# Activations loaded in two column halves with weight pieces between, row squares moved between later splits, full-height transposes of the sample rows

### Which function is being tuned?

```python
D_MODEL, SEQ, DEC_SEQ, IN_WIDTH = 1024, 512, 64, 4608

def rms_norm(x, g):
    y = x * lax.rsqrt(jnp.mean(x * x, axis=-1, keepdims=True) + 1e-6)
    return y * g

def layer(h, ple, cache):                 # once for 512 prompt rows, once for 64 sample rows
    u = rms_norm(h, g_mix_pre)
    qa, ka, va, qb, kb, vb = split_projection(u, w_in)   # u @ w_in, the stage that the change touches
    oa = band_attention(...)              # 8 heads of 64, learned bias by relative distance
    ob = diff_attention(...)              # 8 heads, two softmax maps
    g_a, g_b = split(sigmoid(u @ w_gate))
    h = h + rms_norm((g_a * (oa @ w_branch_a) + g_b * (ob @ w_branch_b)) @ w_out, g_mix_post)
    f = square(relu(rms_norm(h, g_ffn_pre) @ w_up)) @ w_down
    h = h + rms_norm(f, g_ffn_post)
    return h + sigmoid(h @ w_ple_gate) * rms_norm(ple @ w_ple, g_ple)
```

### What was edited?

The 1024 features of each input tile are loaded as two DMAs of 512 features. The order of issue becomes: first half of tiles 0 and 1, weight piece 0, first half of tiles 2 to 4, weight piece 1, second halves of tiles 0 to 4, weight pieces 2 and 3, the relative bias. TensorE waits for the first halves ahead of its early transposes and for the second halves ahead of feature block 4. ScalarE's squares of the rows, which stood ahead of its splits, stand between its splits of feature blocks 3 to 6, and VectorE's means and GpSimd's roots follow them; weight pieces 2 to 5 change their places in ScalarE's program too. VectorE's preparation of the bias moves behind its third split. The sum over x_row's matmuls (in_between) comes one feature block later. The fifth tile, of 64 rows, is padded with zeros to 128 and turned with the full identity.

```diff
--- before.py
+++ after.py
@@ -274,7 +274,7 @@
         hi_done, lo_done = sem("hi_done"), sem("lo_done")
         w_used = sem("w_used")
         proj_free = [sem(f"proj_free{b}") for b in range(2)]
-        x_loaded = [sem(f"x_loaded{t}") for t in range(QB)]
+        x_loaded = [[sem(f"x_loaded{c}{t}") for t in range(QB)] for c in ("first", "second")]
         rows_loaded, lam_loaded, rel_loaded = sem("rows_loaded"), sem("lam_loaded"), sem("rel_loaded")
         band_made = sem("band_made")
         row_kept, band_kept = sem("row_kept"), [sem(f"band_kept{u}") for u in range(NA)]
@@ -285,6 +285,7 @@
         lam_ready, lam_exped = sem("lam_ready"), sem("lam_exped")
         x_squared, x_mean, x_rooted = sem("x_squared"), sem("x_mean"), sem("x_rooted")
         x_turned, x_kept = sem("x_turned"), [sem("x_kept_even"), sem("x_kept_odd")]
+        x_padded = sem("x_padded")
         x_row_ready, g_hi, g_split = sem("x_row_ready"), sem("g_hi"), sem("g_split")
         first_row_loaded = sem("first_row_loaded")
         tab_loaded = [sem(f"tab_loaded{b}") for b in range(2)]
@@ -358,12 +359,21 @@
                     "(k p) n -> p k n", p=P)
 
             sp.dma_start(gain_rows[0:8], g_mix_pre[0].rearrange("(k p) -> k p", p=P)).then_inc(first_row_loaded, 16)
-            for t in range(QB - 1):
-                sp.dma_start(x_tm[:, t], xp[P * t:P * t + P]).then_inc(x_loaded[t], 16)
-
+
+            def load_x(c, t):
+
+                cols, src = slice(c * D // 2, (c + 1) * D // 2), xs_d if t == QB - 1 else xp[P * t:P * t + P]
+                sp.dma_start(x_tm[0:rows(t), t, cols], src[:, cols]).then_inc(x_loaded[c][t], 16)
+
+
+            load_x(0, 0)
+            load_x(0, 1)
             piece(Count(0), k_half(w_in[0], 0, 2 * AW))
-            sp.dma_start(x_tm[0:SMP, QB - 1], xs_d).then_inc(x_loaded[QB - 1], 16)
-            sp.dma_start(band_sb[:, P:BW], rev[:, 0:2 * REL]).then_inc(rel_loaded, 16)
+            for t in range(2, QB):
+                load_x(0, t)
+            piece(Count(1), k_half(w_in[0], 0, AW))
+            for t in range(QB):
+                load_x(1, t)
 
             def two_tasks(p0, w, cols, done=0):
 
@@ -379,7 +389,8 @@
 
             a_cols = (2 * AW, AW, 0)
             b_cols = (3 * AW + 2 * NB * P, 3 * AW + NB * P, 3 * AW)
-            two_tasks(0, w_in[0], a_cols[0:2], done=1)
+            two_tasks(0, w_in[0], a_cols[0:2], done=2)
+            sp.dma_start(band_sb[:, P:BW], rev[:, 0:2 * REL]).then_inc(rel_loaded, 16)
             for g, at in ((g_mix_post, 8), (g_ffn_pre, 16), (g_ffn_post, 24), (g_ple, 32)):
                 sp.dma_start(gain_rows[at:at + 8], g[0].rearrange("(k p) -> k p", p=P)).then_inc(rows_loaded, 16)
             sp.dma_start(gain_rows[40:41], diff_subln).then_inc(rows_loaded, 16)
@@ -495,18 +506,15 @@
                 pool.tensor_tensor(r_x[0:n, t:t + 1], sq_x[0:n, t:t + 1], neg_half[0:n, 0:1], ALU.pow
                                    ).then_inc(x_rooted, 1)
 
-            for t in range(QB - 1):
-                root_x(t)
-            for p in range(2):
+            for p in range(RING):
                 lo_part(Count(p))
-            for p in range(2, RING):
-                lo_part(Count(p))
-            root_x(QB - 1)
 
             pool.dma_start(ck[:, :].rearrange("p (j n) -> p j n", n=P),
                            cak[:, 0:P].rearrange("(j p) n -> p j n", p=P)).then_inc(ck_loaded, 16)
             pool.dma_start(cv[:, :].rearrange("p (j n) -> p j n", n=P),
                            cav[:, 0:P].rearrange("(j p) n -> p j n", p=P)).then_inc(cv_loaded, 16)
+            for t in range(QB):
+                root_x(t)
             for u in range(2):
                 load_table(u)
 
@@ -633,14 +641,12 @@
 
 
             def square_x(t):
-                act.wait_ge(x_loaded[t], 16)
+                for c in range(2):
+                    act.wait_ge(x_loaded[c][t], 16)
                 n = rows(t)
                 act.activation(x_sq[0:n, t], x_tm[0:n, t], ACT.Square, accum_out=ss_x[0:n, t:t + 1]
                                ).then_inc(x_squared, 1)
 
-            for t in range(QB - 1):
-                square_x(t)
-
             def keep_x(j):
 
                 act.wait_ge(x_turned, j + 1)
@@ -649,14 +655,11 @@
 
             act.wait_ge(gains_ready, 1)
             for k in range(KB):
-                if k < RING:
+                if k < 2:
                     hi_part(Count(k))
-                if k % 2 and k != 3:
+                if k == 1 or k == 5:
                     keep_x(k)
-                if k == RING:
-                    square_x(QB - 1)
                 if k == KB - 1:
-                    hi_part(Count(RING))
                     hi_part(Count(RING + 1))
                 if k == 0:
 
@@ -668,6 +671,19 @@
                 act.activation(act_hi[:, k], x, ACT.Copy, scale=gcol[:, G_PRE + k:G_PRE + k + 1]).then_inc(g_hi, 1)
                 if k == 0:
                     keep_x(3)
+                if k == 3:
+                    hi_part(Count(2))
+                    hi_part(Count(3))
+                    square_x(0)
+                    square_x(1)
+                if k == 4:
+                    square_x(2)
+                if k == 5:
+                    keep_x(7)
+                    square_x(3)
+                if k == 6:
+                    square_x(QB - 1)
+                    hi_part(Count(RING))
             act.wait_ge(lam_ready, 1)
             act.activation(lam_s[:, 2:4], lam_s[:, 0:2], ACT.Exp).then_inc(lam_exped, 1)
             for n in range(2, 6):
@@ -944,6 +960,7 @@
                 return enter, leave
 
 
+            dve.memset(x_tm[SMP:P, QB - 1], 0.0).then_inc(x_padded, 1)
             for b in range(2):
                 dve.memset(q_pad[b][:, :], 0.0)
                 dve.memset(o_tm[b][SMP:P, QB - 1], 0.0)
@@ -962,11 +979,6 @@
 
                 dve.wait_ge(x_turned, j + 1)
                 dve.tensor_copy(hT[:, j], x_bank(j)[:, 0:T]).then_inc(x_kept[0], 1)
-
-            for t in range(QB - 1):
-                mean_x(t)
-            dve.wait_ge(rel_loaded, 16)
-            dve.tensor_copy(band_sb[:, 0:P], band_sb[:, P:P + 1].broadcast_to([2 * NA, P])).then_inc(band_made, 1)
 
             for k in range(KB):
                 if k % 2 == 0 and k + 2 < KB:
@@ -977,8 +989,11 @@
                                              ).then_inc(g_split, 1)
                 if k == 0:
                     keep_x(0)
-                if k == RING:
-                    mean_x(QB - 1)
+                if k == 2:
+                    dve.wait_ge(rel_loaded, 16)
+                    dve.tensor_copy(band_sb[:, 0:P], band_sb[:, P:P + 1].broadcast_to([2 * NA, P])).then_inc(band_made, 1)
+                for t in {4: (0, 1), 5: (2,), 6: (3, 4)}.get(k, ()):
+                    mean_x(t)
 
             dve.wait_ge(rows_turned, 2)
             done(dve.tensor_copy(gcol[:, 8:41], turn[:, 8:41]))
@@ -1389,15 +1404,16 @@
             pe.transpose(score[:, 0:8], gain_rows[0:8, :], ident[0:8, 0:8]).then_inc(rows_turned, 1)
 
             def turn_x(j, t):
-                n = rows(t)
-                last = pe.transpose(x_bank(j)[:, P * t:P * t + n], x_tm[0:n, t, P * j:P * j + P], ident[0:n, 0:n])
+                last = pe.transpose(x_bank(j)[:, P * t:P * t + P], x_tm[:, t, P * j:P * j + P], ident[:, :])
                 if t == QB - 1:
                     last.then_inc(x_turned, 1)
 
 
             pe.wait_ge(gains_ready, 1)
             for t in range(QB):
-                pe.wait_ge(x_loaded[t], 16)
+                pe.wait_ge(x_loaded[0][t], 16)
+                if t == QB - 1:
+                    pe.wait_ge(x_padded, 1)
                 for j in range(X_EARLY):
                     turn_x(j, t)
 
@@ -1407,8 +1423,10 @@
                 for j in range(X_EARLY + k, X_EARLY + k + 1) if k < KB - X_EARLY else ():
                     pe.wait_ge(x_kept[j % 2], j // 2)
                     for t in range(QB):
+                        if j == X_EARLY:
+                            pe.wait_ge(x_loaded[1][t], 16)
                         turn_x(j, t)
-                if k == KB - 3:
+                if k == KB - 2:
                     for b in range(2):
                         pe.wait_ge(x_kept[b], KB // 2)
                     pe.wait_ge(rows_loaded, 16 * 5)
```

### What did one profiled run look like?

The page is one execution under the profiler, slowest core; times in us unless marked ns, Lnnn a source line. Parts: engine busy times, 40 slices in busy tenths (PEclk is TensorE's granted clock), DMA queues, the critical chain, the costliest instruction groups (busy, mean ns, idle before and its releaser), DMA issues.

```text
span 1171.8 us, 22786 instructions
## 1 busy us (share of the span) xinstructions
PE 1141.7 (97%) x8318; PEld 1085.8 (93%) x8318; DVE 482.7 (41%) x908; ACT 426.5 (36%) x905; POOL 504.0 (43%) x420
## 2 busy tenths in 40 slices
PE   6999999999999999999999899999999999999897
PEld 5888988888888889999999899999999999999897
DVE  3433344555554662112442367214313511442655
ACT  6344444444445444232223353212222221233352
POOL 4533334344543533333445554544434443444641
PEclk9999999999999999999999999999999999999899
DMA  7322222223223222232222212322222222222122
GB/s 218 110 85 90 79 84 70 69 84 93 84 77 88 84 84 64 81 101 81 81 81 82 62 55 74 106 81 81 81 82 86 82 81 81 81 81 86 48 73 81
DMA packets 165097, 98.78 MB, mean 84 GB/s; under 512 B 6393, under 2 KB 160242, under 8 KB 165042
## 3 DMA queue, kind: packets, MB, share of 16 engines
q1 hardware_dynamic: 160114, 83.62, 24.6%
q0 software_dynamic: 4928, 14.42, 3.7%
HBM read 88.57 MB, written 11.02 MB: 85 GB/s over the span
## 4 chain that ended last, share of the span: by engine, by line
PE 91%; DVE 6%; ACT 1%; issue 1%; DMA 1%; SPq 0%; DVEq 0%; ACTq 0%
PE proj L1354 75%; PE turn_out L1516 3%; PE score L1434 3%; PE turn_out L1495 2%; PE turn_out L1511 1%; DVE wide L1220 1%; PE turn_out L1466 1%; PE score L1441 1%; DVE hT L1249 1%; ACT prob L684 1%; DMA x_tm<-x_sample 1%; DVE prob L1043 1%; PE score L1382 1%; PE turn_out L1528 1%; DVE act_lo L1238 1%
## 5 line engine op out<-in xcount | busy, mean ns | idle before, releaser
L465 POOL TENSOR_TENSOR w_lo<-w_raw,w_hi 128x512 fp32r<-128x512 f32 x292 | 394.2, 1353 | 585.8 <-ACT w_hi L632 585.4
L1354 PE MATMUL proj<-act_hi,w_hi 128*128 128x288 f32 x1600 | 362.4, 308 | 8.6 <-DVE act_lo L1238 3.5
L1354 PE MATMUL proj<-act_lo,w_hi 128*128 128x288 f32 x1600 | 344.1, 297 | 0.0
L1354 PE MATMUL proj<-act_hi,w_lo 128*128 128x288 f32 x1600 | 343.4, 296 | 0.0
L632 ACT ACTIVATE w_hi<-w_raw 128x512 fp32r<-128x512 f32 x292 | 182.2, 627 | 378.8 <-PE proj L1354 377.8
L1354 PEld LDWEIGHTS proj<-act_hi,w_hi 128*128 128x128 f32 x1600 | 255.2, 190 | 29.2 <-issue 16.6
L1354 PEld LDWEIGHTS proj<-act_hi,w_lo 128*128 128x128 f32 x1600 | 258.8, 190 | 0.0
L1354 PEld LDWEIGHTS proj<-act_lo,w_hi 128*128 128x128 f32 x1600 | 258.7, 190 | 0.0
L1354 PE MATMUL proj<-mid_hi,w_lo 128*128 128x288 f32 x640 | 137.3, 295 | 0.0
L1354 PE MATMUL proj<-mid_hi,w_hi 128*128 128x288 f32 x640 | 137.3, 295 | 0.0
L1354 PE MATMUL proj<-mid_lo,w_hi 128*128 128x288 f32 x640 | 137.2, 295 | 0.0
(11 more groups left out here) (203 smaller groups left out, 1082.9 us busy)
## 6 DMA issues: line engine op xcount, KB each, us to landing
w_raw<-w_in SPq DMA_DIRECT2D x72, 256.0 KB, 2.9
w_raw<-w_up SPq DMA_DIRECT2D x64, 256.0 KB, 2.8
w_raw<-w_down SPq DMA_DIRECT2D x64, 256.0 KB, 2.8
w_raw<-w_gate SPq DMA_DIRECT2D x32, 256.0 KB, 2.7
w_raw<-w_branch_b SPq DMA_DIRECT2D x16, 256.0 KB, 2.9
w_raw<-w_out SPq DMA_DIRECT2D x16, 256.0 KB, 2.8
w_raw<-w_ple_gate SPq DMA_DIRECT2D x16, 256.0 KB, 2.8
out<-k_tm POOLq DMA_DIRECT2D x12, 256.0 KB, 3.7
```

Source lines behind the costliest of these rows:

```text
L465: pool.tensor_tensor(w_lo[:, slot], w_raw[:, slot], w_hi[:, slot].bitcast(F32), ALU.subtract).then_inc(lo_done, 1)
L1354: last = pe.matmul(out[:, h], w[:, slot, at], x[:, k, HALF * h:HALF * h + HALF], start=(k == 0 and s == 0), stop=(k == blocks - 1 and s == 2))
```

### What were the times without the change?

| | us |
|---|---|
| Time before, median of 3 (lowest to highest) | 1174.48 (1174.08 to 1174.96) |
| Profiled execution: its time | 1173.4 |
| Profiled execution: span of the trace | 1171.8 |
| TensorE matmul busy | 1141.7 (97%) |
| VectorE / ScalarE / GpSimd busy | 482.7 / 426.5 / 504.0 |
| Chain that ended last | TensorE 91%, VectorE 6%, ScalarE 1%, issue 1%, DMA 1% |

### What was predicted before the run?

The prediction took input loads to bound the kernel's start, with TensorE busy from 14.4 us on. Its terms, -2.6 (start) + 0.5 (transposes, squares) - 0.5 (pace), summed to -2.6 us: 1171.9 us, range 1169.9 to 1173.7.

### Faster or slower?

Change in run time: -0.27%.

| | before | changed |
|---|---|---|
| Median (lowest to highest), 9 executions each | 1174.48 us (1172.14 to 1175.1) | 1170.69 us (1169.19 to 1174.56) |
| Ratio, 95% interval | | 0.9973 (0.9963 to 0.9982) |
| Profiled execution: time, span | 1173.4, 1171.8 | 1174.56, 1173.0 |
| Second profiled execution: time, span | | 1170.91, 1169.3 |

The kernel is faster by 0.27%, about 3.2 us by the ratio; the difference of the medians is 3.8 us. The execution that was profiled first happens to be the slowest of the nine (the other eight took 1169.19 to 1171.28 us), so it shows what an execution above 1174 us does, and a second trace of the same kernel shows where the gain comes from.

A forecast was written before the change was run, and what follows sets the result against it.

The forecast's parts named there:

- TensorE is bound by the input loads until its first step: Kernel start: input loads bound it; TensorE is busy nearly without a break from 14.4 us, so an earlier start shortens the whole.
- the start comes 2.6 us earlier: First projection step: starts near 11.8 us instead of 14.38, as early transposes need 1.1 MB of input instead of 2.3 MB.
- the forecast 10.1: Early transposes on TensorE: the last tile's are done near 10.1 us, where they were done near 12.7.
- full-height transposes of the sample tile cost 0.3 us: TensorE, sample tile: turning it at full height costs an estimated 0.3 us in all.
- the full pace may come earlier and give 0.5 us on average: TensorE's early steps at half pace (3.22 us for 12 matmuls, later 1.80): closer packed transposes may end this sooner, worth 0.5 us.
- the squares on ScalarE make TensorE wait 0.2 us at blocks 4 to 7: ScalarE, squares (1.06 us each) among the splits: block 6's split is ready just as TensorE wants it; 0.2 us allowed.
- the way to the other side: Blocks 4 to 7: spread squares and later splits hold up TensorE some 3 to 4 us; the time ends at 1175.5 us.
- the forecast of 2.6: Whole kernel: the summed gain of 2.6 us, from the earlier start, two costs and the sooner full pace.

### Why was the prediction right, and which of its terms missed?

The prediction was 1171.9 us (1169.9 to 1173.7), faster; the measured median is 1170.69 us against 1174.48 before.

**The main cause is the earlier start.** Loading the input in two halves, with the squares moved out of the way, lets the first projection step start at 12.45 us instead of 14.38, and all behind it follows: the first softmax starts at 41.76 us instead of 44.49, 2.7 us earlier, and from there to the end the traces take 1127.5 and 1127.3 us. With whole rows loaded as before, and all the rest of the change kept, the kernel took 1174.84 us instead of 1170.22 (kernel before on the same chip: 1173.71); with the halves kept and the squares put back ahead of the splits it took 1176.24 (kernel before on the same chip: 1174.56). So both were slower than the kernel before, by 0.14% and 0.16%: neither part pays without the other. In the traces of the five altered kernels the stretch behind the first softmax took 1125.9 to 1128.7 us, without following the start, which moved from 12.4 to 18.6 us. That spread is as large as the gain. It goes roughly with the clock: the two shortest have a mean granted clock of 0.994 and 0.995 over the execution, the longest 0.992.

Point by point:

1. *That TensorE is bound by the input loads until its first step, and hardly idle afterwards, so that an earlier start shortens the whole by as much.* Right, within the spread behind the start. With the squares put back the first step moved from 12.45 to 18.57 us, the first softmax by 6.0 us, and the time by about 5.2 us (from the ratios to the kernel before, as the two ran on different chips).

2. *That the start comes 2.6 us earlier.* The mechanism is right, the size was off: it was 1.9 us (14.38 to 12.45), and 1.7 in another execution. The estimate took the pace at which whole tiles had landed before. But from 3 to 8 us the DMA engines moved 273 GB/s in 1174 packets, 647 of them under 2 KB, where before they moved 392 GB/s in 527 packets, 48 of them under 2 KB; the weight piece issued ahead of tiles 2 to 4 is among the small ones. The engines were busy for 82% of this stretch instead of 99%, so the packets explain only a part of it (by estimate half), and the rest is open. Tile 2's first half was there at 7.67 us (8.23 in the other execution), and the last early transposes ended at 10.7 (10.9) instead of the forecast 10.1.

3. *That full-height transposes of the sample tile cost 0.3 us.* Wrong in sign. At its own height of 64 rows the tile's weight load stands idle for 0.17 us before each block's last transpose, and the matmuls behind it take 1.78 us instead of 1.59. With padding a block takes 2.14 us instead of 2.42, which is 0.8 us over three blocks. With the padding alone undone the kernel took 1172.71 us instead of 1170.22; more than the blocks explain, and the rest is not settled. In the one trace of that kernel the first softmax was only 0.4 us later. The Trainium skill ("TensorEngine Tiling (Array Packing)", section Key Properties) says that a change of the tiling mode drains TensorE; the gap of 0.17 us before the 64-row load and none before the padded one agree with it.

4. *That the full pace may come earlier and give 0.5 us on average.* In part. In the trace that the sum below goes by, the first step and its transposes took 4.28 us instead of 4.37 (12.45 to 16.73, and 14.38 to 18.75), a gain of 0.1 us. In the other execution they took 4.2 us, and 4.1 and 3.7 in the two kernels that alter only when GpSimd's w_lo runs. The gain is 0.1 to 0.7 us from execution to execution, 0.3 on average over these four. The profile gives the granted clock as 1.00 in this stretch before and after; the pace is read from the matmuls.

5. *That the squares on ScalarE make TensorE wait 0.2 us at blocks 4 to 7.* About right as a sum in the trace without the long split: from the start of block 4 to the end of the first half of block 7 the changed kernel took 7.76 us (23.50 to 31.26), and the kernel before 7.61 (26.38 to 33.99). But the danger there, which was named as the way to the other side, has another form than a full ScalarE. In one execution VectorE's split of block 7 took 3.83 us instead of 0.82, since it met GpSimd's w_lo; TensorE waited 2.27 us, its clock was granted at half from 34 to 37 us, and that execution took 1174.56 us, as much as before the change. The chain led through ScalarE's late squares to a split that GpSimd's w_lo overtook. Three of 21 executions of the changed kernel were above 1173.4 us; that all three met w_lo so is not shown.

In sum 1.9 us from the start and 0.85 from shorter steps (0.28, 0.30 and 0.28 at blocks 1 to 3), with the 0.1 of the first step and 0.15 given back, make the 2.7 us that the traces show at the first softmax. That the forecast of 2.6 came so close is luck in part: in these traces the start was overrated by 0.7 us and the pace by 0.4, and the padding, taken for a cost of 0.3, gave about 0.85, which is 1.1 the other way. The medians differ by 3.5 to 3.8 us; the remaining microsecond is not placed by two traces.

### What carries over to other kernels?

When a stage starts only after a load, ask which part of the load its first step reads, load that part first, and move every other reader of the full data (here the squares) behind it: without the second move this kernel took 1.7 us more than before the change (1176.24 and 1174.56 us, on the same chip). When estimating when such a part lands, don't carry over the pace of large transfers: with a weight piece among the first halves the rate was 273 GB/s instead of 392. And look at what the new schedule brings side by side on VectorE and GpSimd: where the two met by 0.1 us a split of 0.82 us took 1.34, 2.61 or 3.83 us, and the execution with 3.83 took 1174.56 us instead of about 1170.

### What did the runs show of the hardware?

- A VectorE instruction with two SBUF inputs (act_lo from hT and act_hi, 0.82 us alone) that meets a pair of GpSimd's w_lo (1.25 us each) can wait for one or both of them, and then takes 0.6 us. It waited for both where they had begun 0.76 us before it (2.36 us). Where they began 0.7 us after it, with 0.1 us of it left, the traces of three kernels differ. In the changed kernel it took 3.83 us, to 0.6 us behind both. With whole rows it took 2.61 us, to 0.6 us behind the first (an estimate, with 1.27 us for the first), and the pair took 3.04 us instead of 2.5. With the sample tile at its own height it took 1.34 us and was over before either, and the pair took 2.99 us. It isn't slowed while GpSimd issues DMAs: 0.82 us, starting inside a 1.43 us stretch of table loads. The Trainium skill ("SBUF — State Buffer", section Who interferes with whom) says that a VectorE instruction with two SBUF inputs contends with a GpSimd instruction that reads SBUF and not with one that only writes it; the waits behind w_lo, which reads w_raw and w_hi, agree. It also has the one that starts first keep the ports; the 2.36 us agree, and the split from 28.82 with w_lo from 29.54 (3.83 us) doesn't as its times stand, though GpSimd's times in a trace are rough.
- Such a wait can hit a tiny instruction as hard as a large one: a 128x1 difference took 3.98 us, ending 1.3 us before the last of four w_lo in a row, and 4.01 us in a second kernel, against 1.25 us in the kernel before.
- In these traces turning 64 rows in the midst of 128-row work cost more than turning 128 rows, of which half are zeros: 2.42 us against 2.14 for a block with its 12 matmuls.
